# First sums, bias products, exponentials, the samples' turn, splits and gate products moved within one decoder layer

**Profiler page.** How to read it: one execution, slowest core, us unless ns; L and a number is a source line. 1 busy time by engine, 2 the same in 40 slices (tenths; PEclk the granted TensorE clock), 3 DMA queues, 4 the chain that set the end, 5 groups by cost and what they waited for, 6 DMA issues and landing times.

```text
span 1294.7 us, 17548 instructions; the slowest of 8 cores (1285.8 to 1294.7 us)
## 1 busy us (share of the span) xinstructions
PE 1220.2 (94%) x6587; PEld 1036.8 (80%) x6587; DVE 804.1 (62%) x1262; ACT 536.8 (41%) x980; POOL 279.9 (22%) x316
## 2 busy tenths in 40 slices
PE   5799999999999999999999998989999989889995
PEld 4588888888888888888888797777888776789995
DVE  6576646565656555555558887656443563769983
ACT  6523543131322223232345656444333433567772
POOL 2311234133232313131410000000031420404410
PEclk9899999999999999999999999889999967789998
DMA  7221112121212221121154232323152643748991
GB/s 239 59 80 49 34 54 82 41 71 42 69 49 71 68 69 67 49 82 49 33 167 143 90 67 88 104 66 122 36 148 73 192 149 83 249 147 258 295 277 34
DMA packets 42395, 134.16 MB, mean 104 GB/s; under 512 B 7983, under 2 KB 11768, under 8 KB 41320
## 3 DMA queue, kind: packets, MB, share of 16 engines
q1 hardware_dynamic: 31648, 114.05, 28.5%
q0 software_dynamic: 5568, 11.85, 3.3%
q10 hardware_dynamic: 5096, 7.13, 1.8%
HBM read 130.62 MB, written 5.91 MB: 105 GB/s over the span
## 4 chain that ended last, share of the span: by engine, by line
PE 79%; DVE 9%; ACT 5%; issue 4%; DMA 2%; POOL 1%; SPq 0%; ACTq 0%; DVEq 0%; POOLq 0%
PE ps L932 10%; PE ps L921 9%; PE ps L920 9%; PE ps L922 9%; PE ps L887 9%; PE ps L888 9%; PE ps L889 9%; PE ps L934 4%; DVE w_lo L792 2%; PE ps L2653 2%; PE ps L2654 2%; PE ps L2655 2%; ACT w_hi L784 2%; PE ps L1644 1%; PE ps L1489 1%
## 5 line engine op out<-in xcount | busy, mean ns | idle before, releaser
L792 DVE TENSOR_TENSOR w_lo<-w_raw,w_hi 128x1024 fp32r<-128x1024 f32 (+2 forms) x243 | 260.5, 1086 | 104.8 <-ACT w_hi L784 104.1
L784 ACT ACTIVATE w_hi<-w_raw 128x1024 fp32r<-128x1024 f32 (+2 forms) x243 | 214.0, 897 | 103.2 <-PE ps L889 72.0
L887 PE MATMUL ps<-h,w_hi 128*128 128x512 f32 (+3 forms) x464 | 180.0, 388 | 3.4 <-DVE acc L2409 2.4
L889 PE MATMUL ps<-h,w_lo 128*128 128x512 f32 (+3 forms) x464 | 178.2, 384 | 0.0
L888 PE MATMUL ps<-h,w_hi 128*128 128x512 f32 (+3 forms) x464 | 178.1, 384 | 0.0
L2409 DVE TENSOR_TENSOR acc<-acc,ps 128x512 f32<-128x512 f32 x128 | 86.5, 686 | 52.4 <-PE ps L889 51.8
L920 PE MATMUL ps<-block,w_hi 128*128 128x512 f32 x288 | 112.2, 390 | 0.1
L922 PE MATMUL ps<-block,w_lo 128*128 128x512 f32 x288 | 112.1, 389 | 0.0
L921 PE MATMUL ps<-block,w_hi 128*128 128x512 f32 x288 | 112.0, 389 | 0.0
L792 DVE TENSOR_TENSOR w_lo<-factor_sums,w_hi 128x512 fp32r<-128x512 f32 x72 | 49.7, 691 | 97.7 <-ACT w_hi L784 97.5
L784 ACT ACTIVATE w_hi<-factor_sums 128x512 fp32r<-128x512 f32 x72 | 45.1, 628 | 156.6 <-PE ps L889 68.4
(11 more groups left out here) (381 smaller groups left out, 2673.0 us busy)
## 6 DMA issues: line engine op xcount, KB each, us to landing
w_raw<-w_chunks SPq DMA_DIRECT2D x203, 512.0 KB, 4.6
x_again<-x_t ACTq DMA_DIRECT2D x4, 1024.0 KB, 6.4
x_quarter<-x_t SPq DMA_DIRECT2D x3, 1024.0 KB, 13.3
w_raw<-w_chunks SPq DMA_DIRECT2D x8, 384.0 KB, 5.9
buf_b<-cache_b POOLq DMA_DIRECT2D x4, 512.0 KB, 3.8
h_scaled<-bias_rows POOLq DMA_DIRECT2D x14, 128.0 KB, 4.2
x_quarter<-x_t SPq DMA_DIRECT2D x2, 512.0 KB, 7.8
h_scaled<-bias_rows POOLq DMA_DIRECT2D x6, 160.0 KB, 3.9
```

What stands on the lines that cost most here:

```text
L784: last = act.activation(dst(hi_of), src, ACT.Copy)
L792: last = dve.tensor_tensor(dst(lo_of), src, dst(hi_of).bitcast(F32), ALU.subtract)
L887: pe.matmul(out, hi, r_hi, start=(first and n == 0), stop=False, skip_group_check=not (first and end))
L889: last = pe.matmul(out, lo, r_hi, start=False, stop=(end and n == tiles - 1), skip_group_check=not (first and end))
```

**Starting point.**

| | us |
|---|---|
| median of 3 runs | 1295.96 (1290.91 to 1296.5) |
| the profiled execution, its own time | 1296.61 |
| its span, slowest core (core 2) | 1294.7 |
| span of the other cores | 1285.8 to 1294.1 |
| PE busy | 1220.2 (94%) |
| DVE busy | 804.1 (62%) |
| ACT busy | 536.8 (41%) |
| POOL busy | 279.9 (22%) |

**Reference program.**

```python
x = half_ffn(x, ffn1...)                 # x + 0.5*rmsnorm(silu(h@w_gate) * (h@w_up) @ w_down), h = rmsnorm(x)
h = rmsnorm(x, mix_pre_g)
qa, ka, va, fa, qb, kb, vb, ga, gb = split(h @ w_in)     # ga, gb: 1024 columns each
A = fox_attention(qa, ka, va, cumsum(log_sigmoid(fa + b_f)))          # 8 heads
B = dilated_attention(qb, kb, vb, rel_bias)  # windows (128,1),(512,4),(2048,16), 4 heads each
y = (sigmoid(ga) * (A @ w_proj_a) + sigmoid(gb) * (B @ w_proj_b)) @ w_out
x = x + rmsnorm(y, mix_post_g)
x = half_ffn(x, ffn2...)
```

**Modification.** Six things: the squares of quarters 2 and 3 come earlier, and their sums one gate product later; the bias products, which followed the first up tile, stand between its eight k tiles, and their constants are loaded after the first half of the first quarter of x; in attention B the exponential of the far part of heads 1 to 3, and the reciprocal behind it, come one part later than they did; the samples' exponentials, scale and turn come later; three weight chunks are split at earlier steps; and the sixteen gate products, one to a part before, stand in pairs at eight parts.

```diff
+BIAS_ORDER = (4, 0, 1, 2, 3, 5, 6)
 def schedule():
-    s += [("gate1", 0, 0), ("up1", 0, 0)] + bias[4:5] + bias[:4] + bias[5:] + [("gate1", 1, 0), ("pre_sum", 0), ("pre_sum", 1)]
-    s += [("pre_square", 2), ("pre_square", 3)] + scale(0, 0) + [("up1", 1, 0)] + scale(1, 0) + [("pre_sum", 2), ("pre_sum", 3)]
-    s += [("gate1", 0, 1), ("up1", 0, 1), ("norm", 0)] + scale(0, 1) + [("gate1", 1, 1), ("norm", 1), ("up1", 1, 1)] + scale(1, 1)
+    bias = [bias[n] for n in BIAS_ORDER]
+    s += [("gate1", 0, 0)] + sum((ahead(step) for step in bias), []) + [("up1", 0, 0)] + bias + [("pre_square", 2), ("pre_square", 3)]
+    s += [("gate1", 1, 0), ("pre_sum", 0), ("pre_sum", 1)] + scale(0, 0) + [("up1", 1, 0)] + scale(1, 0)
+    s += [("gate1", 0, 1), ("pre_sum", 2), ("pre_sum", 3), ("up1", 0, 1), ("norm", 0)] + scale(0, 1) + [("gate1", 1, 1), ("norm", 1), ("up1", 1, 1)] + scale(1, 1)
...
-    gate_parts = [(0, 4), (0, 5), (0, 6), (0, 7), (1, 0), (1, 3), (1, 4), (1, 5), (1, 6)] + [(2, part) for part in range(7)]
-    fill.update({at: [gate] for at, gate in zip(gate_parts, gates)})
+    gate_parts = [(0, 3), (0, 5), (0, 7), (1, 3), (1, 6), (2, 1), (2, 3), (2, 6)]
+    fill.update({at: gates[2 * n:2 * n + 2] for n, at in enumerate(gate_parts)})
...
-             (1, 3): [("sample_load", b) for b in range(NB)] + [("sample_rows",)], (1, 5): [("sample_exps",)],
-             (1, 6): [("sample_scale",)], (1, 7): [("sample_turn",)],
+             (1, 3): [("sample_load", b) for b in range(NB)] + [("sample_rows",)], (1, 7): [("sample_exps",)],
+             (2, 0): [("sample_scale",)], (2, 2): [("sample_turn",)],
...
-                s += [("exp", h + 1)] if part == len(DCHUNKS) - 1 else []
-                s += [("recip", "b", h + 1)] if part == 5 else []
+                s += {4: [("exp", h + 1)], 5: [("exp_far", h + 1)], 6: [("recip", "b", h + 1)]}.get(part, [])
 def splits_at():
+    early = {("values", VALUE_COL["a", 1], 0, "again"): ("scores", 3), ("values", VALUE_COL["a", 1], 1, "again"): ("turn", "a", 2, 1),
+             ("values", VALUE_COL["b", 2], 1): ("turn", "a", 5, 1)}
+    early = {CHUNK_NO[name]: step for name, step in early.items()}
-        at.setdefault(key(steps[place]), []).append(u.n)
+        at.setdefault(early.get(u.what, key(steps[place])), []).append(u.n)
 build():
+        def pe_bias(pe, n):
+            step = ("bias", n)
+            pe_ready(pe, step)
+            if n < len(BIAS_PIECES):
+                g, c0, c1 = BIAS_PIECES[n]
+                pe.matmul(bank_of(step, c1 - c0)[0:3 * HPG, :], rb[:, :], sel_c[n], start=True, stop=True).then_inc(mm_done, 1)
+                return
...
+        def pe_first_up(pe, step):
+            stationary = weights(step, P, 0)
+            wait_h(pe, 2)
+            pe.wait_ge(sel_in, sels_done)
+            pe.wait_ge(S("rb_one"), 2)
+            for k in range(KD):
+                (hi, lo), part = stationary(k), blk[k // 4]
+                out = bank_of(step, HALF)
+                pe.matmul(out, hi, part[:, k % 4, 0, :], start=(k == 0), stop=False, skip_group_check=True)
+                pe.matmul(out, hi, part[:, k % 4, 1, :], start=False, stop=False, skip_group_check=True)
+                last = pe.matmul(out, lo, part[:, k % 4, 0, :], start=False, stop=(k == KD - 1), skip_group_check=True)
+                if k < KD - 1:
+                    pe_bias(pe, BIAS_ORDER[k])
+            last.then_inc(mm_done, 1)
...
                 act.activation(near, near, ACT.Exp, bias=st[:, 0:1], accum_out=st[:, 3:4])
-                act.activation(far, far, ACT.Exp, bias=st[:, 0:1], accum_out=st[:, 4:5]).then_inc(ex_done, 1)
+                if hd == 0:
+                    act_exp_far(act, hd)
...
-                    pool.wait_ge(x_in[0], 16)
+                    pool.wait_ge(x_first, 16)
                     pool.dma_start(rb[0:N_BUCKETS, :], A["rel_bias"]).then_inc(sel_in, 16)
```

More of the change, by code:

```diff
@@ L877, in pe_first_gate @@
                     last = pe.matmul(out, stationary(k)[0], blk[k // 4][:, k % 4, 1, cs], start=False, stop=(k == KD - 1))
+            last.then_inc(mm_done, 1)
[6 more added lines that the diff above has]
+                return
+            for g in range(3):
+                both = rb_both[:, g, :, :].rearrange("p b h -> p (b h)")
+                pe.matmul(ps[0:RB, PRODUCTS["bias", 5].bank, (g + 1) * P:(g + 2) * P], both, sel_s[:, g, :], start=True,
+                          stop=True)
+                last = pe.matmul(bank_of(step, NB, 256 + g * NB)[0:RB, :], both, sel_n, start=True, stop=True)
+            last.then_inc(mm_done, 1)
+        def pe_first_up(pe, step):
[11 more added lines that the diff above has]
+                    pe_bias(pe, BIAS_ORDER[k])
             last.then_inc(mm_done, 1)
@@ L1583, in act_scores, with act_exp_far @@
                 act.activation(near, near, ACT.Exp, bias=st[:, 0:1], accum_out=st[:, 3:4])
-                act.activation(far, far, ACT.Exp, bias=st[:, 0:1], accum_out=st[:, 4:5]).then_inc(ex_done, 1)
+                if hd == 0:
+                    act_exp_far(act, hd)
+        def act_exp_far(act, hd):
+            st = small[:, hd % 2, :]
+            far = row_parts("b", hd)[0]
+            act.activation(far, far, ACT.Exp, bias=st[:, 0:1], accum_out=st[:, 4:5]).then_inc(ex_done, 1)
         def act_pair_sel(act, p):
@@ L2260, in _ @@
                         act_pair_sel(act, p)
+                elif kind == "exp_far":
+                    act_exp_far(act, step[1])
                 elif kind == "exp":
@@ L2587, in _ @@
                     pe.wait_ge(S("ones_set"), 3)
[L2588 to L2595, removed]
-                elif kind == "bias":
[L2598 to L2604, removed]
+                elif kind == "bias":
+                    continue
                 elif kind == "pre_sum":
@@ L2618, in _ @@
                         pe_first_gate(pe, step)
+                        continue
+                    if step == ("up1", 0, 0):
+                        pe_first_up(pe, step)
                         continue
```

**Predicted.** The prediction took TensorE to bound the whole span, its matmuls busy for 94%. It summed 6.8 (sums) + 6.5 (splits, exponentials) + 3.5 (clock) - 3 (new wait) = 14 us, giving 1282 us, range 1271 to 1292 us.

**After the run.** New time over old: 0.9956, so close to no change.

| | before | changed |
|---|---|---|
| median, us | 1296.81 | 1293.01 |
| changed over before | | 0.9956, 95% interval 0.9939 to 0.9973 |
| profiled execution, its own time | 1296.61 | 1290.52 |
| its span, slowest core | 1294.7 | 1288.6 |
| spans of its cores | 1285.8 to 1294.7 | 1269.7 to 1288.6 |

The kernel is faster by 0.44%, near 6 us. Both medians take in some executions in which the cores of one die ran several per cent longer at a lower granted clock; the ratio leaves these out, and without them the median of the changed kernel is 1291.7 us. The pair of profiled executions lies 6.1 us apart. Three lines of the page of the changed kernel (its slowest core is core 6): the span, the busy time of the engines, and the granted clock in 40 slices; then the clock of the kernel before.

What follows compares the result with a forecast made beforehand.

Steps and rivals of the forecast that it cites:

- forecast to gain about 4 us: First stage: 6.8 us of waits for the sums go, less 3 us of new wait for the bias constants.
- A wait that goes away comes off the end nearly in full: Whole span: TensorE's matmuls are busy for 94%, so a removed wait shortens the time nearly fully unless another replaces it.
- The sums for tokens 512 to 1023 lose their waits of 5.2 and 1.6 us: First stage: earlier square trees and one gate product between (5.6 us of matmuls) remove these waits for VectorE, 6.8 us.
- Three microseconds of new wait for the bias constants at the head of the first up product: First up product: starts at about 21.2 us, constants formerly needed at 27.0 us, transfers perhaps 2 us earlier; costs 3 us.
- Earlier splits and later exponentials, 6 to 7 us: Low-half waits (about 7 us), 3.2 us before a gate product, 3.1 us at samples' exponentials: half gained, 6 to 7 us.
- The clock gives 3 to 4 us back: Low clock after waits, 0.71 around the sums and 0.81 from 1030 to 1060 us, recovers: 3 to 4 us in all.
- The way to the other side: two gate products at one part starve ScalarE and VectorE, and the wait at the head takes its full 6 us: Attention B: 2 us more at each of eight parts, 6 us wait at head: 1303 us; slower by over 0.5%: 0.06.

**Why the prediction was wrong, and where it was right.**

The measured 1293.0 us lies 1 us outside the range of 1271 to 1292 us, and the gain is 0.44%, near 6 us, where 14 us had been forecast. The main cause is the front of the kernel: **the bias products between the k tiles of the first up product cost about 4.5 us, where that stage had been forecast to gain about 4 us.** With them back in a block behind the up product, all else as changed, the kernel takes 1284.8 us, 0.9921 of the time before (0.9896 to 0.9947), which is within the range.

- *A wait that goes away comes off the end nearly in full.* It held in direction, but idle time was the smaller part of both outcomes. What moved the time most was the granted clock. From 1010 to 1085 us the low clock, as length times (1 - clock), cost 11.1 us before and 4.5 us after in the mean of eight cores (17.0 and 5.25 us on the slowest ones), while the waits of TensorE on the slowest cores from 1000 to 1090 us only went from 9.1 to 7.7 us.
- *The sums for tokens 512 to 1023 lose their waits of 5.2 and 1.6 us.* They are gone on all eight cores, but 2.9 to 3.1 us came back as a wait for the low half of a split, which VectorE now makes after the scalings of the first two tile pairs. That leaves under 4 us of this term in waits.
- *Three microseconds of new wait for the bias constants at the head of the first up product.* This is the step that failed most: it priced the move at the wait alone. The wait was sized fairly (1.1 to 6.5 us on the seven cores that have it, 2.9 us in the mean of eight). Its consequence was put at nothing. On these seven cores the clock falls to 0.50 during the wait or up to 2.3 us behind it, and as thin products (33 rows by 12 columns of weights, where dense ones have 128 by 128) stand between all tiles behind it, it stays low for 17 to 31 us; on the slowest core that takes in all of 27 to 48 us, though TensorE counts as busy for every microsecond. Two runs tell the wait from the thin products. With the wait but the bias products behind the up product, the low clock behind the wait was over 3 to 5.3 us after it (on two cores it did not fall there), and the kernel took 1285.2 us. With the bias products between the tiles of the next product, where their constants have landed, the clock was 1.00 from 27 to 48 us on seven of eight cores. Four kernels were profiled with the changed front, 32 cores in all. On five of them the clock did not fall: these came to a wait that all kernels have near 717 us at 709.5 to 712.3 us, the others at 716.7 to 725.6 us. The forecast also left out that the interleaving takes time of its own: at a clock of 1.00 the up product and the bias products took 12.4 us, as against 10.4 us one behind the other.
- *Earlier splits and later exponentials, 6 to 7 us.* The splits were misread: the waits for `w_lo` were added up over a line, and the 2.2 us one belongs to a product whose split was not moved. The two products that the moved splits feed waited 3.26 and 1.58 us before and 2.28 and 1.31 us after, 1.25 us less in place of half of 7 us. The section from the wait near 717 us to one near 988 us, where they stand, gained 2.1 us in all. Attention B was undersized: its changes are worth 9.7 us (with all of them taken back the kernel takes 1299.1 us, 1.0031 of before).
- *The clock gives 3 to 4 us back.* Right in kind, and off in size and place: in attention B it is most of the gain, and in the first stage it is the loss.
- *The way to the other side: two gate products at one part starve ScalarE and VectorE, and the wait at the head takes its full 6 us.* On the slowest core the second half came, the first did not. Pairs are needed: with the exponentials and samples' steps changed but single gate products the kernel takes 1300.9 us (1.0035 of before), with pairs but those steps as before 1297.2 us (1.0011), with both 1293.0 us (0.9956). Each alone leaves or puts other waits of 2 us and more, and the clock behind them stays low (0.77 and 0.83 from 1060 to 1085 us, mean of eight cores); together it is 0.94.

The Trainium skill, "TensorE: Matmul & The Clock Gate", section "What's actually happening", says that "the default state is throttled, and activity releases the throttle". The traces agree for the dense products (the clock was back 3 to 5.3 us after the wait). With thin products between the tiles, a TensorE that the profile shows as busy for 21.00 of 21 us stayed at 0.50.

Left open: whether it is the few rows, the few columns or the order of the two kinds that keeps the clock down; what let two cores wait 2.3 and 2.4 us without a fall while another fell with 1.1 us; and what the first sums and the early splits are worth each by itself, as neither was run alone. Two reckonings of the two together differ. The ratios leave them about 0.5 us (the kernel with the block gains 10.2 us, less 9.7 us for attention B, each measured beside a different front). The sections of the profiled executions give them more: with the block, the kernel reaches the wait near 717 us 4.5 us earlier than the kernel before, and gains 2.4 us from there to the wait near 988 us.

**What to carry to other kernels.**

Before small products are spread between dense ones, look at what stands ahead of them. In these runs, thin products between the tiles right behind a wait of TensorE went with a low clock of 17 to 31 us, dense matmuls behind a like wait with 3 to 7 us, or with none. The thin products in one block had a low clock of their own, of 3 to 14 us, even with no wait ahead; between the tiles of a later product, where nothing was waited for, they had none on seven of eight cores. Read the granted clock stretch by stretch beside the busy time, since a stage may be "100% busy" at half speed. When a wait is taken away, list the wait next in line with its length, and count with two moves that each do little doing something together.

**What was not expected of the hardware.**

- TensorE at 0.50 of its clock for over 20 us while 21.00 of 21 us count as busy (core 6, 27 to 48 us), a piece of 33 x 512 against 12 columns taking 1.88 us in place of 1.02 us.
- The same thin products between tiles at a clock of 1.00 where it had not fallen before: on core 0 of the changed kernel, and on seven cores with them one product later. The length of the wait alone does not decide it: in the kernel with the pairs alone two cores waited 2.3 and 2.4 us and kept the clock at 1.00, in the changed kernel another fell to 0.50 behind 1.1 us.
- A block of thin products lets the clock fall to 0.50 with no wait ahead (core 3 of the kernel before, from about 30.5 us on, in a block that began at 27.25 us), while TensorE counts as busy.
- The cores of one execution part over it: spans of 1269.7 to 1288.6 us in the changed kernel, against 1285.8 to 1294.7 us before. The metric takes the slowest, so that the core on which the clock held up (1269.7 us) brings nothing.
